# Constant matmuls between the steps of prompt attention in a two-layer decoder step

### What does this kernel compute?

```python
def nsa_block(...):   # for each block of queries: three branches, summed by gates
    return g[..., 0:1] * o_cmp + g[..., 1:2] * o_slc + g[..., 2:3] * o_win

def masked_softmax(s, mask):
    p = jax.nn.softmax(jnp.where(mask, s, -1e30), axis=-1)
    return jnp.where(mask, p, 0.0)
```

### What was edited?

A helper multiplies constants into a PSUM region whose content is not used. TensorE calls it eight times with the float32 identity (128 columns) at the start of the stage, ahead of the wait for the masks, and once ahead of the transposes of every step of the first four query tiles, with the bfloat16 identity and masks (384 columns), into the bank that the transposes of the step then overwrite. In each step the wait for that bank (`moved`) now stands ahead of the product, and the wait for the scaled probabilities behind it.

```diff
+def constant_products(pe, out, left, right, n):
+
+    for _ in range(n):
+        pe.matmul(out, left, right, start=True, stop=True)
...
                 y, a, n = steps[x]
                 t, r, part = pairs[y]
                 m = size(y)
-                pe.wait_ge(scaled, 2 * y + (a + n - 1) // m + 1)
                 if x >= 2:
                     pe.wait_ge(moved, x - 1)
+                if t < 4:
+                    constant_products(pe, g.ps[:, 4 + x % 2, 0:3 * P], ident, masks[:, :, :].rearrange("p a n -> p (a n)"), 1)
+                pe.wait_ge(scaled, 2 * y + (a + n - 1) // m + 1)
                 for j in range(a, a + n):
...
                 mm.then_inc(summed, 1)
 
+            constant_products(pe, g.ps[:, 7, 0:P], g.ident, g.ident, 8)
             pe.wait_ge(masks_ready, 1)
             scores(0)
```

### What did one profiled run look like?

How to read it: one execution, slowest core, us unless ns; L and a number is a source line. 1 busy time by engine, 2 the same in 40 slices (tenths; PEclk the granted TensorE clock), 3 DMA queues, 4 the chain that set the end, 5 groups by cost and what they waited for, 6 DMA issues and landing times. The chain is left out here.

```text
span 3692.1 us, 63888 instructions
## 1 busy us (share of the span) xinstructions
PE 3401.0 (92%) x26683; PEld 2934.1 (79%) x26683; DVE 1500.3 (41%) x2722; ACT 866.5 (23%) x1625; POOL 642.0 (17%) x433
## 2 busy tenths in 40 slices
PE   8898897898878869999999998999987999999999
PEld 5666666554446649999999997888867999999999
DVE  4465666422366672323232234523423332222322
ACT  2233222111256622211011112332322211111110
POOL 0000000203000004222222223221103322222221
PEclk9899898999699979999999999999998999999999
DMA  2000000303200041211111102111114111111111
GB/s 103 21 17 11 25 8 14 127 27 82 77 1 1 2 165 40 75 57 51 44 51 34 51 29 106 35 53 66 44 46 156 47 49 37 56 34 40 51 40 66
DMA packets 78161, 188.53 MB, mean 51 GB/s; under 512 B 28460, under 2 KB 42604, under 8 KB 75772
## 3 DMA queue, kind: packets, MB, share of 16 engines
q1 hardware_dynamic: 61324, 144.08, 11.2%
q0 software_dynamic: 12272, 40.38, 3.4%
q10 hardware_dynamic: 4352, 1.05, 0.1%
HBM read 160.56 MB, written 29.04 MB: 51 GB/s over the span
## 5 line engine op out<-in xcount | busy, mean ns | idle before, releaser
L190 PE MATMUL ps<-ff_x,ff_wh 128*128 128x384 f32 (+1 forms) x3960 | 774.8, 328 | 0.0
L190 PEld LDWEIGHTS ps<-ff_x,ff_wh 128*128 128x128 f32 x3960 | 668.7, 188 | 0.8
L190 PE MATMUL ps<-ff_x,ff_wl 128*128 128x384 f32 (+1 forms) x2112 | 465.4, 328 | 0.0
L190 PEld LDWEIGHTS ps<-ff_x,ff_wl 128*128 128x128 f32 x2112 | 360.7, 188 | 0.0
L541 DVE TENSOR_TENSOR resid<-resid,ps 128x384 f32 (+1 forms) x240 | 113.3, 528 | 390.2 <-PE ps L190 390.2
L190 PE MATMUL ps<-ff_hh,ff_dh 128*128 128x384 f32 (+1 forms) x1056 | 233.9, 329 | 9.2 <-DVE ff_hl L533 4.6
L190 PE MATMUL ps<-ff_hh,ff_dl 128*128 128x384 f32 (+1 forms) x1056 | 233.4, 329 | 0.0
L190 PE MATMUL ps<-ff_hl,ff_dh 128*128 128x384 f32 (+1 forms) x1056 | 233.2, 329 | 0.0
L528 DVE TENSOR_TENSOR ff_prod<-ff_silu,ps 128x384 f32<-128x384 f32 x132 | 62.3, 528 | 349.6 <-PE ps L190 349.6
L266 POOL TENSOR_TENSOR ff_wl<-ff_w,ff_wh 128x1024 fp32r<-128x1024 f32 x44 | 111.8, 2541 | 500.4 <-ACT ff_wh L408 500.4
L190 PEld LDWEIGHTS ps<-ff_hh,ff_dh 128*128 128x128 f32 x1056 | 180.4, 188 | 11.0 <-DVE ff_hl L533 5.8
(11 more groups left out here) (596 smaller groups left out, 6172.6 us busy)
## 6 DMA issues: line engine op xcount, KB each, us to landing
ff_w<-in_wg SPq DMA_DIRECT2D x44, 512.0 KB, 3.2
ff_w<-in_wu SPq DMA_DIRECT2D x44, 512.0 KB, 3.2
ff_wd<-in_wd POOLq DMA_DIRECT2D x48, 256.0 KB, 3.1
ff_wd<-in_wd POOLq DMA_DIRECT2D x32, 320.0 KB, 3.3
rw_w<-in_w_rwkv SPq DMA_DIRECT2D x14, 512.0 KB, 3.3
ns_past<-in_cache_slc SPq DMA_DIRECT2D x48, 128.0 KB, 2.2
np_w<-in_w_nsa SPq DMA_DIRECT2D x8, 652.0 KB, 8.1
resid<-in_x SPq DMA_DIRECT2D x1, 4352.0 KB, 14.8
```

What stands on the lines that cost most here:

```text
L190: mm = pe.matmul(g.ps[:, bank + c, 0:n], w[:, k, :], x[:, o:o + n], start=(first and i == 0), stop=(last and i == 2))
```

### How fast was the old version?

| what | value |
|---|---|
| time, median of 3 runs | 3692.79 us (3690.01 to 3693.93) |
| profiled execution, its own time | 3693.8 us |
| its span | 3692.1 us |
| TensorE (PE) busy | 3401.0 us, 92% of the span |
| VectorE (DVE) / ScalarE (ACT) busy | 1500.3 us (41%) / 866.5 us (23%) |
| granted TensorE clock, mean of the span | 0.956 |
| transposes of prompt attention | 592, in the span from 958 to 1289 us |

### What happened to the run time?

The edit hardly moved the run time (+0.21%).

The changed kernel is slower: 3697.98 us (median of 12 runs, 3693.14 to 3706.33) against 3691.67 us for the kernel before (12 runs). The ratio is 1.0021, with a 95% interval from 1.0012 to 1.0031, or 4 to 11 us. The profiled execution took 3698.69 us.

A forecast was written before the change was run, and what follows sets the result against it. It took a loop of scores, maxima, exponent and transposes to bound each pair. A 9 us clock gain less likely 2 us for step products gave about -7 us; it predicted 3686 us, 8 times in 10 between 3677 and 3696.

The forecast's parts named there:

- I expect the clock to hold for most of the two tiles, say 9 us of the 12: Prompt attention, query tiles 0 and 1: the added products keep TensorE mostly at 2.4 GHz, gaining 9 us of up to 12.
- the eight opening products fill the wait for the masks: Start of prompt attention: the eight products occupy TensorE's wait for the masks, helping hold the clock; no separate cost given.
- at most 6 us, likely 2: Product before the first transposes of each of 32 pairs: lengthens the loop where transposes did not wait, by this much.
- the forecast's 12 us: Tiles 0 and 1 of prompt attention: 67.9 us measured against about 55 at full clock, so the clock is worth up to 12.
- The counter case: Clock falls behind the first scores anyway; 56 steps pay up to 0.4 us, some 8 on the loop: 3700 us; slower 0.13.

### Why was the prediction wrong?

The forecast was 3686 us, 6 us faster; the kernel became slower by 0.21% (0.12 to 0.31%), and the time lies above the range.

**The main cause: the products stand on the path, and buy back little clock.** In prompt attention, 340.1 us became 345.2 in the profiled executions. The eight opening products hold up the first scores by 2.6 us: these start 4.50 us after the stage before instead of 1.93. The product ahead of the transposes lengthens nearly every pair of tiles 0 to 3, by 0.26 us at 1.2 GHz and 0.13 to 0.15 at 2.4. That is 1.8 us in tile 0, about 1.1 in tile 1 (34.43 us with the products ahead of the transposes, 33.35 with them behind the values, at nearly equal clock), 0.95 each in tiles 2 and 3, 0.1 behind them, 4.9 in all. Against these 7.5 us, the clock that comes back earlier in tile 1 gives some 3.6 us, of which 1.2 are lost again in a short fall in tile 2. That leaves 5.1 us, where the measured medians differ by 6.3. By the runs the larger part goes with the opening: alone it cost 6.6 us (3 to 10), the steps' products alone 2.6 (0 to 6).

**What is shown.** With the opening alone the first scores again came 4.50 us after the stage before, and the time was 1.0018 times that of the kernel before (1.0009 to 1.0027). With the steps' products alone they came after 1.93 us, and tile 3, at full clock throughout, took 41.06 us instead of 40.10. With most of these products moved behind the matmuls with the values, where TensorE waits for the exponents, and no opening, tile 3 took 40.10 us again with TensorE 2.7 us busier, and the ratio was 1.0000 (0.9991 to 1.0008). The price of a place is read from these lengths; the ratios of the last two, 1.0007 (0.9999 to 1.0016) and 1.0000, are not clear of each other. The runs' granted clock was 0.957 in the median with and without the change, so the loss did not come with a lower clock on the whole.

**The step that failed first: "I expect the clock to hold for most of the two tiles, say 9 us of the 12".** The clock fell in tile 0 as before. Low clock in the stage went from 61 to 48 us, which gave some 2.4 us net, not 9. With five further products in the 2.56 us gap behind the first scores, which left 1.39 us of it idle, the fall came about one pair later and no more. Three times as many products in tiles 0 and 1, behind the values, brought the clock back inside tile 0 and the stage to 333.9 us. The Trainium skill, page "TensorE: Matmul & The Clock Gate", Part 1, says that "the default state is throttled, and activity releases the throttle". That agrees with the low clock of these executions: 61 us without products, 48 with one per step behind the values, 27 with three in tiles 0 and 1. The Trainium skill's section on HAM oscillation, on the same page, puts the loss of the clock down to idle gaps longer than any in this loop. Here the clock fell in a gap of 2.56 us and, with that one half filled, just behind one of 1.76 us.

**The second: "the eight opening products fill the wait for the masks".** The row behind it shows 1.93 us of wait, but TensorE could begin only 1.04 us into it, so 0.83 us were left to fill, while eight float32 products take 2.02 us at full clock and 3.52 at half. This term was left out of the sum.

**The third, a size: "at most 6 us, likely 2" for the step products.** They cost 4.9. The forecast let part of them fall into waits. But in the kernel before, the transposes of a pair followed the masks' matmul at once, and ScalarE sat idle 2.23 us until they ended; the product added to that wait (2.36 us).

**What was right, and what was luck.** A microsecond at low clock is worth about 0.2 us here, as the forecast had it: with one product per step behind the values tile 1 got 4.2 us shorter for 20 us less of it, and the forecast's 12 us stand against 61 us of low clock. The counter case, that the clock falls all the same and the steps then pay some 8 us on the loop, gave 3700 us; the kernel took 3698. Its fall of the clock came true. But up to 0.4 us for each of 56 steps make up to 22 us, and why 8 of them would be on the loop it did not say. That its time was so near is in part luck: the steps paid 4.9 us, and the opening, which it did not price, another 2.6. To "slower" the forecast gave a chance of 0.13.

**Open.** The opening alone cost 6.6 us (3 to 10), of which its trace shows 2.6 at the first scores and 1.4 in tile 1. The rest goes with a granted clock of 0.954 in the median (0.957 before): that is some 22 us more at low clock, by the 0.2 us above an estimated 4 us. An opening of three products, which delays the first scores by only 0.4 us, still gave 1.0013, with 0.955. Why the clock was lower there is not known. And the 13 us of low clock that the changed kernel saved in its one traced execution do not show over the runs: the median clock is 0.957 with the change, with the steps' products alone and in the kernel before; with three products per step behind the values in tiles 0 and 1 it is 0.960.

### What carries over to other kernels?

Work that is added to keep TensorE's clock up must stand where TensorE waits in every turn of the loop, found as idle time ahead of an instruction in the timeline; "not full" on the average is not such a place. Ask for each wait when the engine can begin to fill it, not how long it is, and take the filler's length at both clock levels. Then ask how much clock comes back: in the traces here one small product per step moved the return by some 20 us, worth about 4, and it took three per step to bring it back a tile earlier.

### What did the runs show of the hardware that was not expected?

- The clock stayed at 1.2 GHz for tens of microseconds while TensorE was over 80% busy (8.32 of 10 us in the changed kernel, 23.15 of 28 with the gap filled), and stayed at 2.4 GHz in tile 3 of the kernel before, where it was 74% busy (29.79 of 40.10 us).
- All five kernels with products in the steps had 27 to 48 us of low clock in this stage, all three without them 61 to 82, in one execution each.
- The same eight float32 products of 128 columns took 2.02 us in one kernel and 3.52 in two others, by whether the clock fell within 0.3 us of their start. So what an opening costs can differ between executions.
- Up to the first scores the kernel before and the three kernels without an opening run the same code on TensorE, yet the clock fell 1.5 us behind the first scores in the kernel before and 1.9 us behind them with the steps alone, but 0.5 us ahead of them with late products and 0.6 us ahead with the threefold ones (0.86 and 0.85 in the mean of the 1.93 us up to the first scores, against 1.00).
- Half of the 2.56 us gap behind the first scores is one instruction of ScalarE, ACT_TABLE_LOAD, of 1.28 us ahead of the first exponent. Whether issuing it earlier would shorten the gap was not tried.
